# Transposes on VectorE in place of TensorE products in a block inverse, and another spacing of the work between its steps

**Trace summary.** The page is one execution under the profiler, slowest core; times in us unless marked ns, Lnnn a source line. Parts: engine busy times, 40 slices in busy tenths (PEclk is TensorE's granted clock), DMA queues, the critical chain, the costliest instruction groups (busy, mean ns, idle before and its releaser), DMA issues.

```text
span 1067.3 us, 15686 instructions; the slowest of 8 cores (1059.3 to 1067.3 us)
## 1 busy us (share of the span) xinstructions
PE 898.3 (84%) x6340; PEld 522.5 (49%) x6340; DVE 372.3 (35%) x772; ACT 268.4 (25%) x510; POOL 123.5 (12%) x225
## 2 busy tenths in 40 slices
PE   3998999999999998979999999876777678677775
PEld 2776778787878773449778433221212122121121
DVE  5965556657465644524565111000000000000001
ACT  5563435253443514322335112000000000000001
POOL 5621011111120211002530000000000000000000
PEclk9999899999999998979999999999999999999999
DMA  8522212121222219792457999999999999999996
GB/s 255 189 89 60 72 49 89 48 88 57 79 60 61 79 58 298 248 333 84 138 198 221 328 342 325 329 341 328 342 325 338 329 329 340 323 342 325 332 337 207
DMA packets 67111, 232.50 MB, mean 218 GB/s; under 512 B 9312, under 2 KB 9568, under 8 KB 66016
## 3 DMA queue, kind: packets, MB, share of 16 engines
q1 hardware_dynamic: 67040, 231.51, 66.5%
HBM read 230.95 MB, written 0.52 MB: 217 GB/s over the span
## 4 chain that ended last, share of the span: by engine, by line
PE 46%; DMA 38%; DVE 8%; ACT 5%; issue 2%; SPq 0%; POOL 0%; ACTq 0%
DMA w_more<-w_down 11%; DMA w_more<-w_up 10%; DMA w_more<-w_g 9%; PE ps L568 9%; PE ps L576 7%; PE ps L638 6%; PE ps L579 5%; PE ps L577 5%; DMA w_raw<-w_up 4%; DMA w_raw<-w_down 2%; PE ps L743 2%; DVE w_lo L550 2%; PE ps L749 2%; ACT w_hi L543 1%; DMA w_raw<-w_z 1%
## 5 line engine op out<-in xcount | busy, mean ns | idle before, releaser
L568 PE MATMUL ps<-w_more,n 128*64 128x512 f32 x592 | 155.7, 620 | 53.3 <-DMA w_more<-w_up 33.9
L576 PE MATMUL ps<-xhl,w_hi 128*128 128x512 f32 x256 | 118.3, 462 | 21.0 <-DVE w_lo L550 20.4
L568 PEld LDWEIGHTS ps<-w_more,n 128*64 128x64 f32 x592 | 32.4, 136 | 167.0 <-DMA w_more<-w_up 79.5
L550 DVE TENSOR_TENSOR w_lo<-w_raw,w_hi 128x768 fp32r<-128x768 f32 (+1 forms) x81 | 88.1, 1088 | 68.4 <-ACT w_hi L543 68.1
L568 PE MATMUL ps<-w_more,hid 128*64 128x512 f32 x304 | 82.9, 627 | 34.0 <-DMA w_more<-w_down 33.7
L577 PE MATMUL ps<-xhl,w_hi 128*128 128x512 f32 x256 | 101.9, 398 | 0.0
L579 PE MATMUL ps<-xhl,w_lo 128*128 128x512 f32 x256 | 101.8, 397 | 0.0
L543 ACT ACTIVATE w_hi<-w_raw 128x768 fp32r<-128x768 f32 (+1 forms) x81 | 71.6, 884 | 81.7 <-PE ps L603 52.2
L1689 DVE TENSOR_SCALAR usb<-ps,st 128x512 f32<-128x512 f32 x11 | 8.3, 751 | 204.6 <-PE ps L568 204.6
L1599 ACT ACTIVATE gT<-ps 128x256 f32<-128x256 f32 x11 | 4.2, 384 | 295.5 <-PE ps L1483 295.5
L576 PEld LDWEIGHTS ps<-xhl,w_hi 128*128 128x128 f32 x256 | 49.0, 192 | 36.8 <-issue 25.1
(11 more groups left out here) (326 smaller groups left out, 1471.2 us busy)
## 6 DMA issues: line engine op xcount, KB each, us to landing
w_more<-w_down SPq DMA_DIRECT2D x76, 512.0 KB, 18.5
w_more<-w_up SPq DMA_DIRECT2D x73, 512.0 KB, 19.0
w_more<-w_g SPq DMA_DIRECT2D x70, 512.0 KB, 19.1
w_raw<-w_dn SPq DMA_DIRECT2D x64, 384.0 KB, 3.3
w_more<-w_out SPq DMA_DIRECT2D x26, 512.0 KB, 11.1
w_raw<-w_g SPq DMA_DIRECT2D x18, 512.0 KB, 18.9
w_raw<-w_z SPq DMA_DIRECT2D x16, 512.0 KB, 7.7
w_raw<-w_q SPq DMA_DIRECT2D x16, 512.0 KB, 5.3
```

The lines of the kernel that those rows point to most:

```text
L550: dve.tensor_tensor(w_lo[:, i % R_W, 0:wide(n)], raw_tile(n), w_hi[:, i % R_W, 0:wide(n)].bitcast(F32), ALU.subtract).then_inc(S("lo_done" ...
L568: ins = pe.matmul(ps[bank][half_rows[half], :], x_half, sides[:, half], start=start, stop=stop)
L576: pe.matmul(o, wh, h_, start=start and clears, stop=False, skip_group_check=skip)
```

**Old kernel.**

| what | us |
|---|---|
| three timed runs | 1070.84, 1075.84, 1086.31 (median 1075.84) |
| span of the profiled execution (core 3, the slowest; its own time is the span, none other is listed) | 1067.3 |
| spans of the eight cores | 1059.3 to 1067.3 |
| TensorE busy | 898.3 (84%) |
| VectorE busy | 372.3 (35%) |
| ScalarE busy | 268.4 (25%) |
| GpSimd busy | 123.5 (12%) |
| HBM read | 230.95 MB, 217 GB/s over the span |

**Task.**

```python
    m = jnp.where(tril_strict, jnp.einsum('bhncd,bhnsd->bhncs', k_beta, k) * decay, 0.0)
    eye = jnp.eye(C, dtype=q.dtype)
    t_mat = lax.linalg.triangular_solve(eye + m, jnp.broadcast_to(eye, m.shape),
                                        left_side=True, lower=True, unit_diagonal=True)
    u = jnp.einsum('bhncs,bhnsd->bhncd', t_mat, v_beta)
    w = jnp.einsum('bhncs,bhnsd->bhncd', t_mat, k_beta * jnp.exp(g)[..., None])
```

**Patch.** The first T (stage "tt") is the transpose of the first Z, made by VectorE's transpose, where TensorE multiplied by an identity into PSUM and ScalarE copied it. At levels 1 to 4 the product for Z and its subtraction go; VectorE writes Z as the transpose of the new T. These matrices have nothing outside 32x32 blocks on the diagonal until level 5, which keeps its product and subtraction. Of the 32 fills of a pass, slot 9 has 1 in place of 3, slots 11 and 12 have 1 in place of 2, and slots 14, 16, 18 and 20, where the products stand, have 1 each.

```diff
--- before.py
+++ after.py
@@ -232,7 +232,7 @@
 HEAD_STAGES.update({12 + 2 * lv: [("xt", lv)] for lv in range(1, LEVELS)})
 
 
-FILL_SLOTS = [s for s in range(13) for _ in range(3 if s == 9 else 2)] + [11 + 2 * lv for lv in range(1, LEVELS)]
+FILL_SLOTS = [s for s in range(13) for _ in range(1 if s in (9, 11, 12) else 2)] + list(range(13, 22))
 KV_SLOTS = list(range(8, 24))
 
 
@@ -491,6 +491,7 @@
 
     A, Tm, Yt, E, Es, cg = (blocks_of(B[name][:, :, :]) for name in ("A", "T", "Yt", "E", "Es", "cg"))
     Z_of = lambda par: blocks_of(B["Z"][:, par])
+    flat_T = B["T"][:, :, :].rearrange("p c n -> p (c n)")[:, 0:TILES * OWN]
     ATb = blocks_of(B["ATb"][:, :, :])
 
     def wide(n):
@@ -709,13 +710,10 @@
                     else:
                         eight(4, lambda o, c, half, rows: pe.matmul(o, kT[:, chunk(c, half)], B["qown"][:, 2 * c + half, :],
                                                                     start=True, stop=True)).then_inc(S("kq"), 1)
-                elif kind == "tt":
-                    pe.wait_ge(S("z0"), i + 1)
-                    pe.wait_ge(S("vt"), i + 1)
-                    products(5, Z, over(ii)).then_inc(S("tt"), 1)
                 elif kind == "y":
                     if e == 1:
                         pe.wait_ge(S("t0"), i + 1)
+                        pe.wait_ge(S("vt"), i + 1)
                         pe.wait_ge(S("at"), i + 1)
                         pe.wait_ge(S("A"), i + 1)
                     else:
@@ -727,7 +725,8 @@
                         pe.wait_ge(S("zev"), 5 * i + e - 1)
                     if e < LEVELS - 1:
                         products(5, Z, Yt).then_inc(S("t"), 1)
-                    products(6, Yt, Z).then_inc(S("x"), 1)
+                    else:
+                        products(6, Yt, Z).then_inc(S("x"), 1)
                 elif kind == "r":
                     pe.wait_ge(S("s"), 7 * h + e)
                     t = e // 2
@@ -879,10 +878,6 @@
                         ins.then_inc(S("kd"), 1)
                     act.wait_ge(S("trv"), i + 1)
                     act.activation(flat(B["vt"][:, par]), ps[5][:, :], ACT.Copy).then_inc(S("vt"), 1)
-                elif kind == "tt":
-                    act.wait_ge(S("tt"), i + 1)
-                    act.wait_ge(S("y"), 5 * i)
-                    act.activation(Tm, quad(ps[5]), ACT.Copy).then_inc(S("t0"), 1)
                 elif kind == "u":
                     act.wait_ge(S("u"), 8 * h + e + 1)
                     rows = half_rows[e % 2]
@@ -1055,6 +1050,9 @@
                             .then_inc(S("at"), 1)
                     else:
                         dve.tensor_tensor(ATb, quad(ps[4]), E, ALU.mult).then_inc(S("at"), 1)
+                elif kind == "tt":
+                    dve.wait_ge(S("z0"), i + 1)
+                    dve.transpose(flat_T, Z_of(par).rearrange("p c n -> p (c n)")).then_inc(S("t0"), 1)
                 elif kind == "y":
                     dve.wait_ge(S("y"), 5 * i + e)
                     dve.tensor_tensor(Yt, quad(ps[4]), over(col(C_LEVEL + e * OWN, OWN)), ALU.mult).then_inc(S("yev"), 1)
@@ -1062,8 +1060,11 @@
                     if e < LEVELS - 1:
                         dve.wait_ge(S("t"), 4 * i + e)
                         dve.tensor_tensor(Tm, Tm, quad(ps[5]), ALU.subtract).then_inc(S("tev"), 1)
-                    dve.wait_ge(S("x"), 5 * i + e)
-                    dve.tensor_tensor(Z, Z, quad(ps[6]), ALU.subtract).then_inc(S("zev"), 1)
+                        dve.wait_ge(S("tev"), 4 * i + e)
+                        dve.transpose(Z.rearrange("p c n -> p (c n)"), flat_T).then_inc(S("zev"), 1)
+                    else:
+                        dve.wait_ge(S("x"), i + 1)
+                        dve.tensor_tensor(Z, Z, quad(ps[6]), ALU.subtract).then_inc(S("zev"), 1)
                 elif kind == "r":
                     dve.wait_ge(S("r"), 7 * h + e)
                     rows = slice((e % 2) * OWN, (e % 2 + 1) * OWN)
```

**Effect.** The kernel now needs 0.84% less time.

In 21 runs of each kernel the changed one takes 1064.87 us (median) where the kernel before takes 1072.84 us. The ratio is 0.9916, with a 95% interval of 0.9897 to 0.9935: about 9 us less (7 to 11). The ratio leaves out runs in which a part of the chip ran at a lower clock; by the medians of all runs the difference is 8 us. The profiled execution of the changed kernel spans 1058.6 us on its slowest core, against 1067.3 us before. The range held the time; the forecast gain of 17.5 us was about twice what came.

The account below looks back on a forecast made before the run. The prediction took TensorE to bound the passes over heads 0 to 6. 23 us saved, less 2.5 for the eighth pass and 3 for new waits, gave about 17.5 us and 1058 us, range 1049 to 1069.

Parts of the forecast that it names:

- let only 0.4 us come back: Slots 9, 11 and 12 lose four fills: 0.4 us of new waits a head allowed, about 3 us in all.
- What the removed products were worth: Per head, four products for Z at 0.48 us and the first T at 0.6: 2.5 us, 23 over nine passes.
- The transposes would hide on VectorE, at 0.3 to 0.5 us each: Five 128x256 transposes replace four subtractions of 0.42 us on VectorE, estimated 0.3 to 0.5 us each, behind y and the fill.
- Without a fill behind the product for T, y would wait: Removing only the group for Z would expose a wait for T's subtraction, 0.42 us from 239.04, before the next y.
- With a fill there, the removed work becomes time: A fill behind the product for T covers its subtraction, so the removed 2.5 us per head becomes time.
- The eighth pass would give its share back to the weights' transfer: The eighth pass runs into a wait of 13.92 us for w_z, which takes its 2.5 us back.
- The gain would pass on to the end: After the heads, weights arriving in a ring of buffers freed by the work set the pace, so the gain moves on.
- its strongest way to fail: Slots 9 to 12: TensorE waits 4 us more a head, or transposes cost several times the subtraction; about 1086 us.

**Why the forecast gain was twice the measured one.**

Terms: T is the inverse that each level extends and Z its transpose, y is the product that needs the new T, the scan is the chain of small matmuls of the head before, and the fills are the large matmuls of the projection that FILL_SLOTS places between them. The main cause: per pass of a head, the removed products took 2.79 us off TensorE, and 1.70 us of that came back, so a pass went from 47.69 to 46.60 us; the forecast let only 0.4 us come back. The moved fills, which were to turn the removed work into time, cost as much as they saved. They took 1.30 us of waits off y and the scan, and put 0.65 us on the transposes of values and keys, 0.57 on the fills themselves and 0.12 on the products for T: with the transposes alone and the fills where they had been, the pass was just as short, 46.56 us, and the whole kernel 0.9894 of the kernel before (0.9831 to 0.9957) against 0.9916 (0.9897 to 0.9935) for the full change.

The measured time of 1064.87 us lies in the forecast range of 1049 to 1069, but that range was wide enough to hold half the gain. The forecast also started from 1075.84 us, the median of the first three runs of the kernel before, which is 3 us above that of 21. So the range says little for the sum, and the steps went as follows.

- **What the removed products were worth.** The forecast, from the starts of instructions in the trace before, read 0.48 us for a product for Z and 0.6 us for the first T, 2.5 us a pass. Measured: 2.70 to 0.61 us for those of Z and 0.70 to 0 for the first T, 2.79 us. That step held, a little low.
- **The transposes would hide on VectorE, at 0.3 to 0.5 us each.** They take 0.445 us (forecast from the 0.42 us subtraction of the same size), and run while TensorE does a fill and the next y. Held. The Trainium skill, in "VectorE: DVE Perf Modes", section "The three transpose paths", states that VectorE transposes 32x32 blocks on their own; that is why level 5, whose inverse fills 64x64, keeps its product. No run here tries the transpose at that level.
- **Without a fill behind the product for T, y would wait.** Right: with the transposes alone, and the fills where they had been, y and the scan took 11.01 us a pass against 9.62, and the products for T 2.41 against 2.14. That is 1.66 us back of 2.79.
- **With a fill there, the removed work becomes time.** This step failed. The waits for T do go (y and the scan 9.71 us), but the fills that were put there came from slots 9, 11 and 12. The forecast allowed 0.4 us a pass for that, as waits, and priced neither a fill that runs alone nor a product for T beside a fill. Measured: 0.64 us at the transposes of values and keys (0.97 to 1.61 us), 0.57 us in the fills, which now come in 23 runs in place of 19 (29.08 to 29.65 us for the same 128 instructions), and 0.39 us in the products for T, each of which now ends against a fill and not against the product for Z (0.51 to 0.61 us). With 0.10 us in y, the scan and the rest it is 1.70 us. Three pairs of fills split in the kernel before, with nothing else changed, cost 0.29 us in the fills and 0.17 us in the pass, so what the shorter runs of fills cost is shown in kind, but not to the full 0.57 us.
- **The spacing by itself.** Put on the kernel with all its products, it made a pass 1.14 us longer and the kernel 1.0105 times as long (1.0058 to 1.0153). That is no small term beside a gain of 2.79.
- **The eighth pass would give its share back to the weights' transfer.** The wait of TensorE for the transfer of w_z, on the chain that ended last, did grow from 13.92 to 14.79 us. Yet from the A (the matrix that is inverted) of pass 7 to that of pass 8 the medians of the cores went from 61.5 to 59.3 us. The cores spread from 57 to 64 us before, so this 2 us is not firm; that the whole share was lost is not what the traces show. The ninth pass gave what was forecast: from its A to the last Z 37.3 us became 34.9.
- **The gain would pass on to the end.** The last Z comes 10.6 us earlier, and the timed difference is 9 us (7 to 11), so most of it passes on. In the two traces the stretch behind the last Z takes 552.3 us after and 549.2 before (medians of the cores). Whether the change causes these 3 us was not isolated: from the first to the last block of the feed-forward part the median core took 362.6 us before and 365.4 after, and about 369 us in all four experiments, also in the one that removed no work and only split pairs of fills. One trace of each can't tell.

The sum again, with measured terms: 1.1 us for each of seven passes and 2.4 us for the ninth give 10.1 us, and the last Z came 10.6 us earlier; the forecast had 2.1 us for each of seven, and 2.5. That 10.1 and 10.6 lie so near is in part luck: up to A of pass 7 only 6.0 us had been gained and not 7.7, as one pass ran at a lower granted clock on six cores, and the eighth pass, counted as nothing, gave 2.2.

How slot 9, which lost two of its three fills, came to wait is in the trace of the kernel after, on core 3 (start us, us):

```profile
268.69 0.69 ACT L866 ACTIVATE sqb<-sqb 128x576 f32<-128x576 f32 x1
...
269.28 0.83 ACT L544 ACTIVATE w_hi<-w_raw 128x768 fp32r<-128x768 f32 x1
...
270.14 0.96 DVE L551 TENSOR_TENSOR w_lo<-w_raw,w_hi 128x768 fp32r<-128x768 f32 x1 [3.05 <-ACT w_hi L544]
...
270.55 0.49 PE L748 MATMUL ps<-nb,kd 128*128 128x128 f32 x2
...
270.87 0.60 PE L698 MATMUL ps<-cst,vT 128*128 128x128 f32 x4
271.02 0.68 DVE L1037 TENSOR_TENSOR kT<-kT,sqb 128x512 f32<-128x512 f32 x1
...
271.62 0.22 DVE L1038 SCALAR_TENSOR_TENSOR qown<-qown,sqb 128x64 f32<-128x64 f32 x1
...
271.89 0.66 PE L701 MATMUL ps<-cst,kT 128*128 128x128 f32 x4 [0.42 <-DVE qown L1038]
```

The inverse root of the sum is ready at 269.38 (ScalarE, 268.69 and 0.69). VectorE works through its list in order, and ahead of the norm stands the split of the next weights (270.14, 0.96 us), which waits for ScalarE's part of it (269.28 and 0.83). The norm starts at 271.02, behind that split, and the transposes of the keys start at 271.89, when it is done. Two fills more in slot 9 used to cover this. The idle time ahead of the transposes of the keys in the whole run of the kernel before, on its slowest core:

```profile
its engine sat idle before it (us, times) until:
  DVE qown L1043: 0.9, 2
```

And in the kernel after (weight loads and matmuls are counted each on their own):

```profile
L701 PE MATMUL ps<-cst,kT x32: 272/273/328, 81.8 to 408.4; 128*128 128x128 f32 x32
its engine sat idle before it (us, times) until:
  DVE qown L1038: 10.2, 14
```

With one fill moved from slot 7 to slot 9 this wait was gone in all passes but the first, and a pass at the full clock fell from 46.60 to 45.86 us. So 0.74 us a pass of the missing gain came of the emptied slot, and not of the idea. That these would be some 5 us over seven passes at the end of the kernel is not shown: with that fill moved the kernel took 0.9884 of the kernel before (0.979 to 0.9979), an interval that holds the 0.9916 of the full change, and in its trace the last Z came only 0.4 us earlier.

The forecast named as its strongest way to fail waits of 4 us a pass more in slots 9 to 12. That had the right place and the wrong size: 0.64 us.

**What to carry to other kernels.**

When filler work is moved to cover a new wait, book its old place as carefully as the new one: name the chain that it covered there, with every instruction that stands ahead of that chain on the in-order engines, and compare its length with what stays. Removing work from a busy engine is worth only what the engine can start sooner; here more than half of 2.79 us, 1.66 us, had covered VectorE's subtraction. And a spacing of work should be tried on its own, with and without the change it serves, as it can cancel itself unseen.

**What the runs showed of the hardware.**

- VectorE's transpose of 128x256 float32 took 0.445 us, from 438 to 447 ns over the 45 instances of one core, against 0.42 us for a subtraction of the same size that reads PSUM.
- A run of full-size matmuls behind small ones pays about 0.1 us at its start (0.34 us to the second start, 0.23 inside the run). A group of sixteen 64x64 instructions takes 0.47 to 0.56 us where another such group stands beside it, and 0.61 us where it stands alone ahead of a fill. Three splits cost 0.29 us of fill time. The first matmuls of a fill behind a product for T, from the kernel after (PEld is TensorE's loading of weights):

```profile
280.42 0.50 PE L577 MATMUL ps<-xhl,w_hi 128*128 128x512 f32 x1
...
280.76 0.39 PE L578 MATMUL ps<-xhl,w_hi 128*128 128x512 f32 x1
280.76 0.19 PEld L580 LDWEIGHTS ps<-xhl,w_lo 128*128 128x128 f32 x1
280.99 0.40 PE L580 MATMUL ps<-xhl,w_lo 128*128 128x512 f32 x1
```

The Trainium skill, in "TensorE: Matmul & The Clock Gate", section "The mechanism", states that a weight load overlaps running matmuls only where their row groups differ. For the start of a run that fits: the small products use one half of the rows each and the fill uses all, so by that rule its first load waits for them. Inside the run the trace differs: a load of 0.19 us starts at 280.76 together with a matmul on the same rows, and the next matmul starts 0.23 us later. The trace decides, and what makes the start of a run dearer is not shown by any run here.
